# Another order of transfers on one DMA queue: halves of expert weights, and the residual in tiles

### Which function is being tuned?

```python
for layer in range(2):
    ...
    h = h + m[2][:, None] * yl                      # residual behind the mixer
    xl = modulate(rmsnorm(h, norm2_g[layer]), m[3], m[4])
    ...
    # hier_moe: gates from a routing matrix, then
    for e in range(N_EXPERTS):                      # 32
        hidden = jax.nn.silu(x @ w_gate[e]) * (x @ w_up[e])
        y = y + gates[:, e:e + 1] * (hidden @ w_down[e])
    ...
    h = h + m[5][:, None] * y
return rmsnorm(h, final_g)
```

### What was edited?

The lower parts of experts get an issue of their own. In the first layer those of experts 2, 3 and 5 are issued right behind expert 0, and that of expert 4 behind the last tile of the residual; in the second layer those of 2, 3, 5 and 4 go out between the mixer's weights and before its output projection, and the routing matrix goes ahead of the same projection. The residual is stored tile by tile, each tile once it is complete; in the second layer only the two tiles of latent tokens are stored and read back. Nothing of the computation changes.

```diff
+            def load_half(l, e, load_it):
+                load_it(weight_turn[l, e][0], dram["expert"][NE * l + e])
...
+                def store_h(tag, t):
+
+                    sp.wait_ge(*seen(sp, f"{tag}.h{t}.1"))
+                    sp.dma_start(dram["h_rows"][:, t * D:(t + 1) * D], h[:, t, :]).then_inc(h_away, 16)
+
                 if l == 0:
                     sp.wait_ge(filled, 96)
                     sp.wait_ge(*passed("pairs"))
                     load_expert(0, 0)
+                    for e in (2, 3, 5):
+                        load_half(0, e, load_down)
                     sp.wait_ge(*seen(sp, "mix3"))
                     sp.dma_start(part(feat_t, 0, DC * T), dram["h"]).then_inc(h_again, 16)
                     load_routing(0)
                     load_expert(0, 1)
                     sp.wait_ge(*seen(sp, "used:wout0"))
-                    load_expert(0, 2)
+                    load_half(0, 2, load_up)
+                    for t in range(NT - 1):
+                        store_h("wo", t)
                     sp.wait_ge(*seen(sp, "used:wout1"))
-                    load_expert(0, 3)
+                    load_half(0, 3, load_up)
+                    store_h("wo", NT - 1)
+                    load_half(0, 4, load_down)
                 else:
...
                     load_expert(1, 0)
                     load(("mla_o", 0))
+                    load_half(1, 2, load_down)
                     load(("mla_o", 1))
+                    load_half(1, 3, load_down)
                     sp.wait_ge(*seen(sp, "used:mla_ukv0"))
                     load_expert(1, 1)
                     sp.wait_ge(*seen(sp, "ev:o7"))
+                    load_half(1, 5, load_down)
+                    load_half(1, 4, load_down)
+                    load_routing(1)
                     sp.wait_ge(*seen(sp, "used:mla_o0"))
-                    load_expert(1, 2)
+                    load_half(1, 2, load_up)
+                    store_h("mo", 2)
                     sp.wait_ge(*seen(sp, "used:mla_o1"))
-                    load_routing(1)
-                    load_expert(1, 3)
+                    load_half(1, 3, load_up)
+                    store_h("mo", 3)
                 sp.wait_ge(*seen(sp, f"n2{l}.tr{NT - 1}.1"))
-                sp.dma_start(dram["h_rows"], part(feat_t, 0, DC * T)).then_inc(h_away, 16)
-                sp.wait_ge(h_away, 16 * (l + 1))
-                sp.wait_ge(*seen(sp, f"n2{l}.x7"))
-                load_expert(l, 4)
+                sp.wait_ge(h_away, 16 * (NT if l == 0 else NT + TC // P))
+                load_half(l, 4, load_up)
                 sp.wait_ge(*seen(sp, last_x))
-                load_expert(l, 5)
+                load_half(l, 5, load_up)
...
-                sp.dma_start(part(feat_t, 0, DC * T), dram["h_rows"]).then_inc(h_back, 16)
+                first = 0 if l == 0 else TC // P
+                sp.dma_start(part(feat_t, first * D, (NT - first) * D), dram["h_rows"][:, first * D:]).then_inc(h_back, 16)
```

### What does the profiler show before the change?

How to read it: one execution, slowest core, us unless ns; L and a number is a source line. 1 busy time by engine, 2 the same in 40 slices (tenths; PEclk the granted TensorE clock), 3 DMA queues, 4 the chain that set the end, 5 groups by cost and what they waited for, 6 DMA issues and landing times. The chain is left out here.

```text
span 1450.8 us, 26275 instructions
## 1 busy us (share of the span) xinstructions
PE 1258.0 (87%) x11497; PEld 748.0 (52%) x11497; DVE 495.5 (34%) x1113; ACT 325.5 (22%) x692; POOL 180.1 (12%) x177
## 2 busy tenths in 40 slices
PE   6999999988888888799879998847899977999872
PEld 3444444366666766546735554426555464555441
DVE  1001657345555563473411111124226451111113
ACT  3211011433332332313211111123222031111111
POOL 0000000111100100000322221140000011222211
PEclk9999999999999998899889999988999988999997
DMA  9231023853433433333999999967111089999994
GB/s 376 109 116 58 1 105 145 303 221 118 177 118 119 173 122 119 146 156 141 352 401 425 425 420 425 403 219 303 59 66 79 29 312 371 420 420 421 421 421 173
DMA packets 40520, 340.58 MB, mean 235 GB/s; under 512 B 10475, under 2 KB 11215, under 8 KB 17684
## 3 DMA queue, kind: packets, MB, share of 16 engines
q1 hardware_dynamic: 27572, 316.57, 55.1%
q0 software_dynamic: 12832, 22.28, 4.3%
HBM read 333.91 MB, written 38.04 MB: 256 GB/s over the span
## 5 line engine op out<-in xcount | busy, mean ns | idle before, releaser
L466 PE MATMUL bank<-xT,ring 128*128 128x512 f32 (+2 forms) x480 | 201.3, 578 | 2.2 <-DMA ring<-in_win 2.2
L1631 PE MATMUL bank<-ring,features 128*64 128x256 f32 x1280 | 154.2, 384 | 17.6 <-DMA ring<-in_expert 10.0
L466 PEld LDWEIGHTS bank<-xT,ring 128*128 128x128 f32 (+1 forms) x480 | 90.4, 190 | 106.7 <-issue 101.2
L1631 PEld LDWEIGHTS bank<-ring,features 128*64 128x64 f32 x1280 | 91.3, 137 | 79.9 <-issue 28.8
L1645 DVE TENSOR_TENSOR features<-bank,features 128x128 f32<-128x128 f32 x65 | 19.0, 293 | 281.5 <-ACT features L1640 281.5
L721 PE MATMUL bank<-ring 64*64 64x64 f32 x2560 | 97.2, 225 | 14.2 <-issue 10.3
L721 PEld LDWEIGHTS bank<-ring 64*64 64x64 f32 x2560 | 85.1, 138 | 38.7 <-issue 29.3
L1961 POOL DMA_INDIRECT results<-features,slot_rows x65 | 64.8, 998 | 216.8 <-DVE features L1682 104.2
L1317 PE MATMUL bank<-ring,h_or_mix 128*128 128x512 f32 x192 | 83.3, 593 | 0.0
L1669 PE MATMUL bank<-ring,features 128*64 128x512 f32 x320 | 80.7, 627 | 0.5 <-ACT features L1657 0.5
L1657 ACT ACTIVATE features<-bank 128x128 f32<-128x128 f32 x65 | 18.1, 279 | 254.1 <-PE bank L1652 254.1
(11 more groups left out here) (325 smaller groups left out, 1848.2 us busy)
## 6 DMA issues: line engine op xcount, KB each, us to landing
ring<-in_expert SPq DMA_DIRECT2D x40, 2048.0 KB, 25.8
ring<-in_ada SPq DMA_DIRECT2D x24, 2048.0 KB, 8.8
ring<-in_expert SPq DMA_DIRECT2D x40, 1024.0 KB, 27.8
features<-in_expert SPq DMA_DIRECT2D x25, 1024.0 KB, 33.0
features<-in_expert SPq DMA_DIRECT2D x9, 2048.0 KB, 30.2
xT<-in_expert SPq DMA_DIRECT2D x8, 2048.0 KB, 26.4
h_or_mix<-in_expert SPq DMA_DIRECT2D x8, 2048.0 KB, 27.5
ring<-in_win SPq DMA_DIRECT2D x6, 2048.0 KB, 7.6
```

The costliest lines, as they stand in the source:

```text
L466: mm = pe.matmul(b[0:m, 0:n], w[:, k, m0:m0 + m], rhs(k), start=k == 0, stop=k == k_n - 1)
L1631: mm = pe.matmul(b[64 * g:64 * g + 64, 0:256].rearrange("p (a n) -> p a n", n=P), x[:, k, half_, :], w[:, :, k, g * P:(g + 1) * P], start= ...
```

### How long did it take before?

| | |
|---|---|
| time, median of 3 | 1459.41 us |
| the profiled execution: its time, its span | 1452.65 us, 1450.8 us |
| TensorE busy | 1258.0 us (87%) |
| VectorE, ScalarE, GpSimd busy | 495.5, 325.5, 180.1 us |
| granted TensorE clock, mean | 0.946 |
| moved by DMA | 340.58 MB, mean 235 GB/s |
| one upper part of an expert, ring slots | 2048 KB, 25.8 us from issue to landing (median) |
| one lower part, ring slots | 1024 KB, 27.8 us from issue to landing (median) |

### Did it help?

Faster: a run takes 0.82% less time than it did.

| | before | after |
|---|---|---|
| median of 8 runs each, on the same chip | 1459.66 us (1455.2 to 1464.63) | 1447.59 us (1441.76 to 1453.06) |
| ratio, 95% interval | | 0.9918 (0.9891 to 0.9945) |
| the profiled execution, its span | 1450.8 us | 1447.3 us |
| moved by DMA | 340.58 MB | 338.48 MB |
| TensorE busy | 1258.0 us | 1266.5 us |

A forecast was written before the change was run, and what follows sets the result against it. The prediction took the landing of each expert stage's last weights, fixed by the bytes left in the stream, as the bound. First layer 8.4 us and second 11 us made 19.4 off 1459.4, so 1440 us, range 1431 to 1451.

The forecast's parts named there:

- The limit of the stages: Both expert stages: transfers run without a gap while TensorE idles late, so the landing of the last weights ends each stage.
- The early lower parts: Lower weights moved into idle time ahead of the expert stages: 7.4 us off the first layer, 10.0 us off the second.
- The store no longer in one block: Residual store, overlapped instead of one block holding the queue 12.8 us: 3 us off the first layer, 1 the second.
- Half of the store and of the read back: Second layer: half the residual's store and half its read back go, 1.05 MB each, 5.0 us off together.
- The hole at the head of the stream: Waits before expert 4's and 7's upper halves leave the queue empty: 2 us taken back in the first layer, 5 second.
- TensorE's room: Late in both expert stages TensorE has room for the gain: 9.9 us idle in two stretches, more after them.
- The first gather: First gather of tokens, on the chain for 13.49 us under queued weights, should end sooner; no separate gain given.
- The way to a slower time: Early halves or tile waits delay first experts' weights or routing table; TensorE starts late, loses about 8 us: 1467; slower 0.05.

### Why the direction was right and the size too large

The main cause of the measured 12.1 us (1459.66 to 1447.59, ratio 0.9918) is the early issue of the lower weight parts. With the weights moved early and the residual stored as before, the kernel took 0.9938 of the time before (0.9915 to 0.9962, 9.0 us less); with the tile stores and the halved residual but the weights where they were, 1.0015 (0.9994 to 1.0037). The routing matrix of the second layer was moved together with the weights and was not tried apart.

The forecast was 1440 us, 19.4 off, with a range of 1431 to 1451. The measured time lies inside it, but not because every step held. Of the 19.4 us, 10.4 were for the early weights, which alone brought 9.0, and 9.0 for the store and the read back of the residual, which alone brought nothing.

**The limit of the stages: right.** The forecast took the landing of the last weights as the end of each expert stage. It read unbroken transfers with TensorE idling late as the sign of it. Cutting seven lower parts, 7.12 MB or 16.9 us of transfer, out of the middle of the streams of the kernel before took 18.3 us off (ratio 0.9874, 0.984 to 0.9907). The Trainium skill, DMA: Bandwidth & Descriptors, section Bandwidth, gives 425 GB/s for one transfer of 16 MB and 435 for the ports; by that rule the 420 to 426 GB/s of these stages is a full stream, and the trace agrees.

**The early lower parts: right, size about right.** The forecast gave the early issue of seven lower parts 17.4 us less 7 taken back for a shorter backlog, 10.4; measured alone, 9.0 (5.5 to 12.4 by the interval).

**The store no longer in one block, 3 us and 1 us: wrong.** The forecast took the 12.8 us for which SyncE's queue was held behind the one large store as time partly lost. The queue was held, the transfers were not: in the kernel before they ran at a share of 1.01 from 1175 to 1180 us, 1.02 to 1185 and 0.98 to 1190, on what stood issued already and the store itself. The hold even did something useful. It kept the weights of experts 4 and 5 out of the way of the token rows that GpSimd stores for the first gather. Without it the rows took 16.2 us to land in the first layer instead of 7.1, and the gather was issued 37.2 us after expert 2's load instead of 30.7. With only the issue of those two experts moved behind the rows, these were 5.4 and 30.7, and the first stage of one execution took 274.0 us instead of 277.9. While the rows were late, from 710 to 720 us, SyncE's queue moved 281 packets and GpSimd's 274, but 3.03 MB against 1.05, as GpSimd's packets were smaller. The Trainium skill, DMA: Bandwidth & Descriptors, section Issuing engines are not separate DMA queues, says that transfers from different engines run on the same 16 DMA engines and interleave; the trace agrees, since the rows go out from GpSimd and the weights from SyncE.

**Half of the store and of the read back, 5.0 us: wrong.** The forecast charged both megabytes to the stream that ends the second stage. The read back is not in it: it is issued behind the last expert's weights, at 1385.36 in the kernel after, and the arithmetic that needs it began at 1436.39. The stored half stood in the full stream of the kernel before. With the tile stores and the halved residual alone, the second stage of one execution was 283.7 us against 285.9, so up to 2 us for it are possible, but the whole kernel gained nothing (ratio 1.0015). In the kernel after it has no such place: when the context half was put back, its store was issued at 1151.03, where the mixer's projection still ran and the transfers had idle time. That kernel took 0.9931 of the time before (0.9905 to 0.9958), against 0.9918 with the half left out; this does not exclude a loss of a few microseconds.

**The hole at the head of the stream: foreseen, too small in the first layer and put at the wrong place.** The forecast took back 2 us in the first layer and 5 in the second, for waits ahead of expert 4's and expert 7's upper parts. In the trace after, the DMA share was 0.66 from 715 to 720 and 0.07 to 725, 6.4 us of idle, and it was expert 6's weights, issued at 724.34, that ended it. They waited 19.6 us for the token rows to be stored out of their place, so the late rows made this hole longer. With the weight side alone, which keeps the hold, the share was 0.70 in the worst five microseconds there, and that stage was the shorter one, 269.1 against 271.9 us. In the second layer the shares of 0.53, 0.71 and 0.68 from 1194.58 to 1209.58 make 5.4 us of idle, again ahead of expert 6 (1201.76), which waited for the routing on VectorE there; a share of 0.61 from 1179.58 to 1184.58, 2 us, is the wait ahead of expert 4 (1182.12) that the forecast named.

**TensorE's room: right.** TensorE was to have idle time left for a faster stream. With the same seven parts cut out of the kernel after, about 12.4 us more came off (6 to 19 by the intervals), where its idle time had promised 13. In one profiled execution of each, the stages were 8.1 and 11.2 us shorter, more than that. TensorE was then busy for 49.5 of the 50 us from 1350, so the room of the second layer is nearly used up.

**The first gather, expected to end sooner: wrong.** The forecast expected the first gather of token rows to end sooner with less queued beside it. In the second layer it took 13.49 us before and 12.83 after, and ended 68.2 and 69.9 us from the start of the output projection. The queues were not free beside it either: expert 6's weights went out 0.15 us behind it, and the transfers moved 53 GB/s from 1200 to 1205, 320 to 1210 and 424 to 1215.

**The way to a slower time** was a later start of the stage at a low clock, 8 us. Part of it came: in the first layer the first gather was issued 34.5 us after expert 2's upper part instead of 30.7. It did not outweigh the gain.

Open: the change as a whole (0.9918, 0.9891 to 0.9945) and its weight side alone (0.9938, 0.9915 to 0.9962) overlap in their intervals, while the summed stages of single executions favour the weight side (549.1 against 552.9 us). These sums are 3.8 us apart, about as much as one stage can differ between executions: the run with the context half put back had a second stage 3.6 us shorter than the kernel after, with more to move. Whether the tile stores cost or save a little beside the early weights isn't settled; that they are not the cause of the gain is. Nor is it shown why the second layer gained nothing when experts 4 and 5 were issued later (284.1 us against 283.7).

### What carries over to other kernels?

Where a stage is bound by one stream of loads, bytes moved into idle time ahead of it pay at the stream's full rate, less the hole that opens at its head when the places run out (here 9.0 us came of 17.4); measure that hole in windows of 5 us, and look which place it waits for. A queue that is held is not a transfer that idles: read the DMA share during the hold before counting it as a gain, and ask what will go first once the hold is gone, since small stores that the next step needs can end up behind megabytes of weights. Bytes that are issued behind the last load of the stage, and needed long after they land, bring little when they go.

### What did the runs show of the hardware that was not expected?

- The first indirect gather of a pair's token rows took 11.4 to 15.4 us from issue to landing in the second layer of the eight traces, and 6.2 us in the first layer of the kernel with the weight side alone, where the other seven had 9.9 to 13.6 us. What sets its length was not isolated.
- 512 KB stores from GpSimd's queue took 5.4 us to land (median of four) when the weights were issued behind the third of the four, and 16.2 us when 6 MB of weights were issued from SyncE's queue in the same 3 us. By the Trainium skill, DMA: Bandwidth & Descriptors, section Queues, rings and completion order, each DMA engine takes turns between its queues packet by packet. The trace agrees: 274 packets of GpSimd's queue and 281 of SyncE's from 710 to 720 us. But turns are not equal rates. The packets were 3.8 and 10.8 KB, and the rows moved 1.05 MB in these 10 us. Estimate from these counts: at that rate the 2.1 MB of rows need 20 us, the median tile less, and the 16.2 is in keeping with that; with equal rates it would be 10 us.
- Executions of one kernel spread more than the changes of one term: the kernel before ran from 1447.52 to 1461.22 us in 21 runs on one chip. Its expert weights were first issued at 603.80 us in its profile and at 608.56 in that of the version with bytes cut in mid-stream, whose code is the same up to there.
